# Output projections of two softmax attentions worked by head halves

## The chip, the core and the metric

The kernel runs on one core of a Trainium2 chip. The metric is the device time of one execution in microseconds (us). TensorE (PE in the profile; its weight loads are PEld) multiplies matrices, ScalarE (ACT) and VectorE (DVE) do the elementwise work, GpSimd (POOL) a few masks and rotations, and the queue of SyncE (SP) issues the transfers of the weights.

## What is computed

Batch 1, 256 rows of width 1024. Twelve stages follow one another: feed-forward, stick-breaking attention, two feed-forwards, a latent attention ("mla"), a feed-forward; then an mLSTM, an MLP, a gated projection ("ple"), a sliding-window attention with sinks ("swa"), an MLP and a last "ple". The change touches the ends of "mla" and "swa". Both are softmax attentions with 16 heads of width 64, whose joined output goes through a 1024 x 1024 matrix:

```python
# mla                                             # swa
scores = jnp.where(mask, scores, -jnp.inf)        # m = max(scores, sink)
p = jax.nn.softmax(scores, axis=-1)               # e = exp(scores - m)
o = einsum('bhqk,bkhd->bqhd', p, v)               # probs = e / (sum(e) + exp(sink - m))
return merge_blocks(o) @ w_out                    # return out @ w_o + b_o
```

After mla, the root-mean-square norm of the projection is added to `x` and the next feed-forward normalises `x`; after swa, `x` times a constant plus the projection is layer-normed.

## The kernel before

Rows lie in two tiles of 128 (`T` = 2). All weights stream through in **units** of 1 MB, of which the kernel has 258. The SP queue loads unit u into one of two raw buffers (`load`, L326) as soon as `unit_ready` says that unit u - 2 has been split. ACT copies it to a rounded high part (`split`, L1046), DVE subtracts to get the low part (L1361); high and low parts have four buffers each, so ACT's split of unit u also waits on `unit_done` until PE is through with unit u - 4. Each product is three matmuls: high x high, high x low, low x high (L532 to L534).

Everything is written out by hand, with one instruction stream for each engine. Nothing in a stream overtakes: an ACT copy that waits holds back every split behind it, and a split that comes late holds back the load of the unit two further on.

**The attention loop** (`attention`: PE L777, ACT L1225, DVE L1556). For each head h PE computes the scores (L786, L787), DVE adds the mask and takes the maxima (L1563 to L1568), ACT exponentiates (L1237), PE transposes the probabilities (`turn_probs`, L794), ACT copies them out of PSUM (`keep_probs`, L1230), and PE multiplies by the values (L804 to L806) into the PSUM tensor `acc`. PE runs two heads ahead with the scores. ACT's order is exp(h), keep_probs(h - 1). DVE divides the outputs by the sums into `scratch_rows` (`outputs`, L1593): heads 0 to 7 within the loop after the maxima of head 11, heads 8 to 15 after the last head.

**The output projection.** Once all 16 heads are divided, `turn_mixed` (L544) transposes the 256 x 1024 result with 16 PE transposes into the four banks of the PSUM tensor `wk`; each bank holds a pair of 128-column pieces. `keep_mixed` copies each pair to its high part on ACT (L1080) and its low part on DVE (L1388), and PE starts on the product as the first pair arrives. Only behind these copies stand, in the streams of ACT and DVE, the splits of four units: the last two of the projection and the first two of the next stage, N0 and N1. Two units of the projection were split before the loop.

`row_product` (L661) takes the four units of the matrix as quarters (h, c): input half h (4 of the 8 pieces) by output half c. It takes (0,0), (1,0) for all rows, and then (0,1), (1,1) row tile by row tile, so that the first row tile is ready (`result`) a quarter of the product (24 matmuls) before the end. `quarters` loads the units in that order.

**Leaving the stage.** ACT and DVE can begin on the first row tile only when `result` is up and their splits of N1 are done: `leave_rms` (L1092) after mla starts on ACT with a table load and a square (L1057), `leave_norm` (L1756) after swa on DVE with two multiply-adds (L1762). Then PE transposes the new `x` (L558 or L560) and starts on N0.

Of the kernel before, what the change touches and what calls it, by code (L numbers as in the profile page):

```python
# [26 lines left out]
P = 128  # L27
# [64 lines left out]
def build(nc, a, out):  # L92
    ctx = ExitStack()
    with ctx:
# [220 lines left out]

        def diagonal(ap):
            return ap.rearrange("p (b n) -> p b n", n=P)[:, 0:3:2, :]
# [3 lines left out]
        def _(sp):  # L321
# [30 lines left out]

            def columns(U, w, col, n):
                w = col_units(w[:, col:col + n * GW])
                for j in range(n):
                    load(U + j, w[j], 8, GW)
# [10 lines left out]
            for s, (name, U, n) in enumerate(plan):  # L367
# [157 lines left out]
        def _(pe):  # L525
# [12 lines left out]
            def turn_mixed(o):  # L538


                for t in range(T):
                    pe.wait_ge(mixed, T * o + t + 1)
# [5 lines left out]
                mix_fresh[0] = o  # L548

# [134 lines left out]

            def ffn(U, H, turn_second, between):
# [91 lines left out]
            def attention(sm, qT, kT, v):  # L777
# [32 lines left out]
                for h in range(HEADS):  # L810
# [3 lines left out]
                    if h:  # L814
                        values(h - 1)
                values(HEADS - 1)
# [7 lines left out]
            def mla_stage(U, turn_second):  # L824
# [49 lines left out]
                attention(mla_s, mla_qT, lambda h: mla_kT[:, h, :], lambda h, t: mla_v[:, t, h * HD:(h + 1) * HD])  # L874
# [77 lines left out]
            def swa_stage(U, turn_second):  # L952
# [15 lines left out]
                attention(swa_s, swa_qT, lambda h: swa_kT[:, h // group, :],  # L968
# [26 lines left out]
            for s, (name, U, n) in enumerate(plan):  # L995
# [33 lines left out]
                if name in ("mla", "mlstm", "swa"):  # L1029
# [6 lines left out]
        def _(act):  # L1036
# [188 lines left out]
            def attention(sm, sink):  # L1225
# [7 lines left out]
                for h in range(HEADS):  # L1233
# [13 lines left out]
            def mla_stage(U):  # L1247
# [21 lines left out]
                attention(mla_s, False)  # L1269
# [30 lines left out]
            def swa_stage(U):  # L1300
# [3 lines left out]
                attention(swa_s, True)  # L1304
# [5 lines left out]
            for s, (name, U, n) in enumerate(plan + [(None, TOTAL, 0)]):  # L1310
# [24 lines left out]
                if name == "mla":  # L1335
                    mla_stage(U)
# [5 lines left out]
                if name == "swa":  # L1342
                    swa_stage(U)
# [9 lines left out]
        def _(dve):  # L1353
# [30 lines left out]
            def keep_mixed(o):  # L1384

                for b in range(KD // 2):
                    dve.wait_ge(mix_high, KD // 2 * o + b + 1)
                    V.tensor_tensor(xTl[:, 2 * b:2 * b + 2, :].rearrange("p k s -> p (k s)"), wk[:, b, :],  # L1388
# [167 lines left out]
            def attention(sm, scale, bias, sink, mixed_before):  # L1556
# [26 lines left out]
                def outputs(c):  # L1583
# [8 lines left out]
                    for t in range(T):  # L1592
# [3 lines left out]
                        if c:  # L1596
                            ins.then_inc(mixed, 1)

                for h in range(HEADS):
# [3 lines left out]
                    if h == 11:  # L1603
                        outputs(0)
                outputs(1)

            def mla_stage(U, outs):
# [35 lines left out]
                attention(mla_s, MLA_W ** -0.5, causal, False, outs)  # L1643
# [88 lines left out]
            def swa_stage(U, outs, nv):  # L1732
# [21 lines left out]
                attention(swa_s, HD ** -0.5, window, True, outs)  # L1754
# [101 lines left out]
            for s, (name, U, n) in enumerate(plan + [(None, TOTAL, 0)]):  # L1856
# [34 lines left out]
                if name in ("mla", "mlstm", "swa"):  # L1891
                    keep_mixed(outs)
# [18 lines left out]
```

## Time and profile before

| | us |
| --- | --- |
| Device time, median of 3 runs | 1779.45 |
| Lowest and highest of them | 1778.5, 1780.82 |
| Device time of the profiled execution | 1777.46 |
| Its span, first to last instruction | 1775.7 |
| PE busy | 1680.2 (95% of the span) |
| PE weight loads busy | 1518.0 (85%) |
| DVE busy | 961.9 (54%) |
| ACT busy | 777.4 (44%) |

The profiled execution took 1777.46 us, of which 1775.7 lie between the first and the last instruction; the difference of 1.8 us lies around the span. All places in the trace below are microseconds from the span's start. PE is busy nearly throughout, so what matters at the edges of a stage is how long PE has nothing to do there, and at which clock it runs.

### The profile page before, as it was taken

Reading aid. Unit: us, or ns where it says so; the run is one execution under the profiler, and the core shown is the slowest. Engines: PE = TensorE matmul, PEld = TensorE weight load, DVE = VectorE, ACT = ScalarE, POOL = GpSimd, SP = SyncE. Lnnn points to the kernel's source line nnn. Section 1 sums busy time; section 2 is a strip of 40 time slices with the busy share of each in tenths; the row PEclk is TensorE's granted clock in tenths of the full one; section 3 lists DMA queues with packets and bytes.
Section 4 is the critical chain, followed back from the end, with each engine's and each line's share of the span. In section 5 each row is a group of like instructions: output and inputs, shape, how many; then the busy total and the mean of one; then the engine's idle time right before and its main releaser. Section 6 shows DMA issues by size and latency. Waiting matters only on the chain.

```text
span 1775.7 us, 24258 instructions
## 1 busy us (share of the span) xinstructions
PE 1680.2 (95%) x10586; PEld 1518.0 (85%) x10586; DVE 961.9 (54%) x1022; ACT 777.4 (44%) x938; POOL 51.0 (3%) x120
## 2 busy tenths in 40 slices
PE   7999998999999999968999999898999889889998
PEld 7999897799999999857899988878998767789986
DVE  5544554454445544556654455565555664655556
ACT  5444534454435444536543444234444434344442
POOL 1000000100000000020000001000000010000000
PEclk9999998999999999989999998989999995799999
DMA  7655363046554655430465545345556440266652
GB/s 228 213 190 190 131 214 119 25 154 213 187 171 153 213 190 182 138 107 17 162 212 187 190 152 182 104 131 191 188 190 196 148 166 1 95 202 190 188 197 72
DMA packets 187720, 283.07 MB, mean 159 GB/s; under 512 B 5672, under 2 KB 142495, under 8 KB 187487
## 3 DMA queue, kind: packets, MB, share of 16 engines
q1 hardware_dynamic: 184702, 271.29, 46.3%
q0 software_dynamic: 2912, 10.24, 1.8%
q8 instruction: 83, 1.36, 0.3%
q14 instruction: 23, 0.18, 0.0%
HBM read 280.46 MB, written 1.05 MB: 159 GB/s over the span
## 4 chain that ended last, share of the span: by engine, by line
PE 82%; DVE 8%; DMA 4%; ACT 4%; issue 1%; POOL 1%; SPq 0%; DVEq 0%; ACTq 0%; POOLq 0%
PE wk L534 13%; PE wk L532 13%; PE wk L533 13%; PE acc L532 12%; PE acc L533 11%; PE acc L534 11%; DVE weights_low L1361 3%; ACT weights_high L1046 2%; PE wk L794 1%; PE wk L787 1%; DMA weights_raw<-ffn_w_in_dram 1%; DMA weights_raw<-mlp_w_up_dram 1%; DMA weights_raw<-mlp_w_down_dram 1%; PE wk L786 1%; PE wk L748 1%
## 5 line engine op out<-in xcount | busy, mean ns | idle before, releaser
L1361 DVE TENSOR_TENSOR weights_low<-weights_raw,weights_high 128x2048 fp32r<-128x2048 f32 x258 | 592.1, 2299 | 564.7 <-ACT weights_high L1046 564.7
L1046 ACT ACTIVATE weights_high<-weights_raw 128x2048 fp32r<-128x2048 f32 x258 | 492.7, 1912 | 263.3 <-PE acc L534 79.2
L532 PE MATMUL wk<-turned_high,weights_high 128*128 128x256 f32 x1936 | 548.2, 283 | 0.0
L534 PE MATMUL wk<-turned_high,weights_low 128*128 128x256 f32 x1936 | 547.8, 283 | 0.0
L533 PE MATMUL wk<-turned_low,weights_high 128*128 128x256 f32 x1936 | 547.8, 283 | 0.0
L532 PEld LDWEIGHTS wk<-turned_high,weights_high 128*128 128x128 f32 x1936 | 371.4, 192 | 3.1 <-issue 0.3
L533 PEld LDWEIGHTS wk<-turned_low,weights_high 128*128 128x128 f32 x1936 | 371.4, 192 | 2.5
L534 PEld LDWEIGHTS wk<-turned_high,weights_low 128*128 128x128 f32 x1936 | 371.4, 192 | 0.0
L532 PE MATMUL acc<-weights_high,hidden_high 128*128 128x512 f32 x616 | 243.0, 394 | 12.1 <-DVE hidden_low L1483 12.1
L533 PE MATMUL acc<-weights_low,hidden_high 128*128 128x512 f32 x616 | 242.0, 393 | 0.0
L534 PE MATMUL acc<-weights_high,hidden_low 128*128 128x512 f32 x616 | 241.2, 392 | 0.0
L532 PE MATMUL acc<-weights_high,turned_high 128*128 128x512 f32 (+2 forms) x556 | 203.3, 366 | 14.5 <-DVE turned_low L1379 5.5
L533 PE MATMUL acc<-weights_low,turned_high 128*128 128x512 f32 (+2 forms) x556 | 199.6, 359 | 0.0
L534 PE MATMUL acc<-weights_high,turned_low 128*128 128x512 f32 (+2 forms) x556 | 199.2, 358 | 0.0
L532 PEld LDWEIGHTS acc<-weights_high,hidden_high 128*128 128x128 f32 x616 | 117.0, 190 | 35.1 <-DVE hidden_low L1483 12.7
L1143 ACT ACTIVATE hidden_high<-hidden 128x512 fp32r<-128x512 f32 x68 | 43.0, 632 | 234.5 <-DVE hidden L1457 234.5
L534 PEld LDWEIGHTS acc<-weights_high,hidden_low 128*128 128x128 f32 x616 | 116.6, 189 | 25.0
L532 PEld LDWEIGHTS acc<-weights_high,turned_high 128*128 128x128 f32 x556 | 108.8, 196 | 34.2 <-issue 8.5
L533 PEld LDWEIGHTS acc<-weights_low,hidden_high 128*128 128x128 f32 x616 | 117.0, 190 | 21.8
L1140 ACT ACTIVATE hidden<-wk 128x512 f32<-128x512 f32 x68 | 40.6, 597 | 204.3 <-PE wk L534 204.2
L534 PEld LDWEIGHTS acc<-weights_high,turned_low 128*128 128x128 f32 x556 | 108.5, 195 | 14.5
L533 PEld LDWEIGHTS acc<-weights_low,turned_high 128*128 128x128 f32 x556 | 108.9, 196 | 13.5
(270 smaller groups left out, 1177.2 us busy)
## 6 DMA issues: line engine op xcount, KB each, us to landing
weights_raw<-ffn_w_in_dram SPq DMA_DIRECT2D x88, 1024.0 KB, 5.1
weights_raw<-ffn_w_out_dram SPq DMA_DIRECT2D x44, 1024.0 KB, 4.9
weights_raw<-mlp_w_up_dram SPq DMA_DIRECT2D x32, 1024.0 KB, 5.5
weights_raw<-mlp_w_down_dram SPq DMA_DIRECT2D x32, 1024.0 KB, 4.9
weights_raw<-sb_w_in_dram SPq DMA_DIRECT2D x12, 1024.0 KB, 5.1
weights_raw<-a_w_in_dram SPq DMA_DIRECT2D x12, 1024.0 KB, 5.1
weights_raw<-ple_w_gate_dram SPq DMA_DIRECT2D x8, 1024.0 KB, 5.0
weights_raw<-sb_w_out_dram SPq DMA_DIRECT2D x4, 1024.0 KB, 4.9
```

The source lines that it names most:

```text
L532: nc.tensor.matmul(dst, lh, rh, start=first, stop=False)
L533: nc.tensor.matmul(dst, lh, rl, start=False, stop=False)
L534: return nc.tensor.matmul(dst, ll, rh, start=False, stop=last)
L748: nc.tensor.matmul(z[:, 0:S], neg_tri[:, :], sp[:, 0:S], start=False, stop=False, skip_group_check=True)
L786: nc.tensor.matmul(s[:, 0:P], qT[:, h, 0:P], kT(h)[:, 0:P], start=True, stop=True)
L787: nc.tensor.matmul(s[:, P:QB], qT[:, h, P:S], kT(h), start=True, stop=True).then_inc(sm["scores_ready"], 1)
L794: mm = nc.tensor.transpose(wk[:, 2 + h % 2, b * P:(b + 1) * P], hid[:, h % 3, b * P:(b + 1) * P], ident[:, :])
L1046: A(whi[:, u % RING, :], raw[:, u % RAW, :], ACT.Copy).then_inc(high_ready, 1)
L1140: A(hid[:, buffer, :], wk[:, bank, :], func).then_inc(act_ready, 1)
L1143: A(hTh[:, buffer].rearrange("p k s -> p (k s)"), hid[:, buffer, :], ACT.Copy).then_inc(hidden_high, 1)
L1361: V.tensor_tensor(wlo[:, u % RING, :], raw[:, u % RAW, :], whi[:, u % RING, :].bitcast(F32), ALU.subtract).then_inc(unit_ready, 1)
```

## The change

For mla and swa the projection is worked by input halves, which are head halves. The units come in the order (0,0), (0,1), (1,0), (1,1) (`by_rows`). Pieces 0 to 3 (heads 0 to 7) are transposed within the loop, after the values of head 12 (`turn_half(name, 0)`), into two banks of `acc` that the outputs of heads 0 to 7 have left. ACT makes their high parts after keep_probs(13), ahead of the exponential of head 15; DVE makes the low parts after the maxima of head 15, ahead of `outputs(1)`. `out_product` then takes unit (0,0) right after the values of head 15, after it transposes pieces 4 to 7 (heads 8 to 15), takes (0,1), and at last (1,0) and (1,1) row tile by row tile. The semaphore `mixed` now counts both halves. The mLSTM stage keeps the old order.

```diff
+        MIXED_AT = {"mla": 0, "mlstm": 2 * T, "swa": 3 * T}
+
+        def mix_bank(name, b):
+
+            return wk[:, b, :] if name == "mlstm" else acc[:, b, 0:BANK] if b < 2 else wk[:, b - 2, :]
...
+            def by_rows(U, w):
+
+                w = quarter_units(w)
+                for h in range(2):
+                    for c in range(2):
+                        load(U + 2 * h + c, w[h, c], 4, BANK)
...
-                    quarters(U + 5, a["mla_w_out"][0])
+                    by_rows(U + 5, a["mla_w_out"][0])
...
-                    quarters(U + 6, a["b_w_o_2"][0])
+                    by_rows(U + 6, a["b_w_o_2"][0])
...
+            def turn_half(name, c):
+
+                for t in range(T):
+                    pe.wait_ge(mixed, MIXED_AT[name] + T * c + t + 1)
+                    for k in range(4 * c, 4 * c + 4):
+                        at = (k % 2) * S + t * P
+                        mm = nc.tensor.transpose(mix_bank(name, k // 2)[:, at:at + P], xn[:, t, k * P:(k + 1) * P],
+                                                 ident[:, :])
+                        if t == T - 1 and k % 2:
+                            mm.then_inc(mix_turned, 1)
...
+            def out_product(U, name, o):
+
+                mix_fresh[0] = o
+                for c in range(2):
+                    wait_unit(U + c)
+                    for t in range(T):
+                        mm = row_tile(U + c, acc[:, t, c * BANK:(c + 1) * BANK], 0, t, BANK)
+                    mm.then_inc(unit_done, 1)
+                    if c == 0:
+                        turn_half(name, 1)
+                for t in range(T):
+                    for c in range(2):
+                        if t == 0:
+                            wait_unit(U + 2 + c)
+                        mm = row_tile(U + 2 + c, acc[:, t, c * BANK:(c + 1) * BANK], 4, t, BANK)
+                        if t == T - 1:
+                            mm.then_inc(unit_done, 1)
+                    if t == 0:
+                        mm.then_inc(result, 1)
...
                     turn_probs(h)
                     if h:
                         values(h - 1)
+                    if h == HEADS - 3:
+                        turn_half(name, 0)
                 values(HEADS - 1)
...
-            def keep_mixed(o):
-
-                for b in range(KD // 2):
+            def keep_mixed(name, o, pairs):
+
+                for b in pairs:
                     act.wait_ge(mix_turned, KD // 2 * o + b + 1)
-                    A(xTh[:, 2 * b:2 * b + 2, :].rearrange("p k s -> p (k s)"), wk[:, b, :], ACT.Copy).then_inc(mix_high, 1)
+                    A(xTh[:, 2 * b:2 * b + 2, :].rearrange("p k s -> p (k s)"), mix_bank(name, b),
+                      ACT.Copy).then_inc(mix_high, 1)
...
                     if h:
                         keep_probs(h - 1)
+                    if h == HEADS - 2:
+                        keep_mixed(name, o, range(2))
...
-                    keep_mixed(outs)
+                    keep_mixed(name, outs, range(0 if name == "mlstm" else 2, KD // 2))
...
-                        if c:
-                            ins.then_inc(mixed, 1)
+                        ins.then_inc(mixed, 1)
...
                     if h == 11:
                         outputs(0)
+                keep_mixed(name, o, range(2))
                 outputs(1)
```

ACT's stream around the end of the mla loop (L1237 exponential, L1230 keep_probs, L1080 high parts of the transposed result, L1046 splits, L1057 the first square of `leave_rms`), before:

```order
L1230 ACTIVATE probs_turned<-wk 128x384 [waits mla_out_ready,mla_probs_turned]
L1237 ACTIVATE hidden,attention_stat<-hidden,attention_stat 128x128 [waits mla_max_ready]
L1237 ACTIVATE hidden,attention_stat<-hidden,attention_stat 128x256
L1230 ACTIVATE probs_turned<-wk 128x384 [waits mla_out_ready,mla_probs_turned] x2
L1080 ACTIVATE turned_high<-wk 128x512 [waits mixed_turned] x4
L1046 ACTIVATE weights_high<-weights_raw 128x2048 [waits unit_done,unit_landed_0]
L1046 ACTIVATE weights_high<-weights_raw 128x2048 [waits unit_done,unit_landed_1]
L1046 ACTIVATE weights_high<-weights_raw 128x2048 [waits unit_done,unit_landed_0]
L1046 ACTIVATE weights_high<-weights_raw 128x2048 [waits unit_done,unit_landed_1]
L1094 ACT_TABLE_LOAD
L1057 ACTIVATE scratch_rows,stat<-acc 128x1024 [waits result_ready]
```

The same place after (L1287, L1280, L1129, L1095 and L1106 are the same operations):

```order
L1280 ACTIVATE probs_turned<-wk 128x384 [waits mla_out_ready,mla_probs_turned]
L1129 ACTIVATE turned_high<-acc 128x512 [waits mixed_turned] x2
L1287 ACTIVATE hidden,attention_stat<-hidden,attention_stat 128x128 [waits mla_max_ready]
L1287 ACTIVATE hidden,attention_stat<-hidden,attention_stat 128x256
L1280 ACTIVATE probs_turned<-wk 128x384 [waits mla_out_ready,mla_probs_turned] x2
L1129 ACTIVATE turned_high<-wk 128x512 [waits mixed_turned] x2
L1095 ACTIVATE weights_high<-weights_raw 128x2048 [waits unit_done,unit_landed_0]
L1095 ACTIVATE weights_high<-weights_raw 128x2048 [waits unit_done,unit_landed_1]
L1095 ACTIVATE weights_high<-weights_raw 128x2048 [waits unit_done,unit_landed_0]
L1095 ACTIVATE weights_high<-weights_raw 128x2048 [waits unit_done,unit_landed_1]
L1144 ACT_TABLE_LOAD
L1106 ACTIVATE scratch_rows,stat<-acc 128x1024 [waits result_ready]
```

Two of the four copies moved ahead of the exponential of head 15; the other two stayed where all four were, ahead of the four splits.

PE's stream from the values of head 14 (L804 to L806) over the transposes (L544) to the product (L532 to L534), before:

```order
L804 MATMUL acc<-work,probs_turned 128x64 [waits mla_probs_kept]
L805 MATMUL acc<-work,probs_turned 128x64
L806 MATMUL acc<-work,probs_turned 128x64
L804 MATMUL acc<-work,probs_turned 128x64 [waits mla_probs_kept]
L805 MATMUL acc<-work,probs_turned 128x64
L806 MATMUL acc<-work,probs_turned 128x64
L544 MATMUL wk<-identity,scratch_rows 128x128 [waits mixed]
L544 MATMUL wk<-identity,scratch_rows 128x128 x7
L544 MATMUL wk<-identity,scratch_rows 128x128 [waits mixed]
L544 MATMUL wk<-identity,scratch_rows 128x128 x7
L532 MATMUL acc<-weights_high,turned_high 128x512 [waits mixed_turned_kept,unit_ready]
L533 MATMUL acc<-weights_low,turned_high 128x512
```

After, PE from the values of head 12 to the transposed probabilities of head 14 (L569 is `turn_half`):

```order
L848 MATMUL acc<-work,probs_turned 128x64 [waits mla_probs_kept]
L849 MATMUL acc<-work,probs_turned 128x64
L850 MATMUL acc<-work,probs_turned 128x64
L569 MATMUL acc<-identity,scratch_rows 128x128 [waits mixed]
L569 MATMUL acc<-identity,scratch_rows 128x128 x3
L569 MATMUL acc<-identity,scratch_rows 128x128 [waits mixed]
L569 MATMUL acc<-identity,scratch_rows 128x128 x3
L838 MATMUL wk<-identity,hidden 128x128 [waits mla_probs_kept,mla_probs_ready]
L838 MATMUL wk<-identity,hidden 128x128 x2
```

And PE from the values of head 15 into unit (0,0), and from its last matmuls over the second half of the transposes into unit (0,1):

```order
L848 MATMUL acc<-work,probs_turned 128x64 [waits mla_probs_kept]
L849 MATMUL acc<-work,probs_turned 128x64
L850 MATMUL acc<-work,probs_turned 128x64
L545 MATMUL acc<-weights_high,turned_high 128x512 [waits mixed_turned_kept,unit_ready]
L546 MATMUL acc<-weights_low,turned_high 128x512
L547 MATMUL acc<-weights_high,turned_low 128x512
```

```order
L546 MATMUL acc<-weights_low,turned_high 128x512
L547 MATMUL acc<-weights_high,turned_low 128x512
L569 MATMUL wk<-identity,scratch_rows 128x128 [waits mixed]
L569 MATMUL wk<-identity,scratch_rows 128x128 x3
L569 MATMUL wk<-identity,scratch_rows 128x128 [waits mixed]
L569 MATMUL wk<-identity,scratch_rows 128x128 x3
L545 MATMUL acc<-weights_high,turned_high 128x512 [waits mixed_turned_kept,unit_ready]
L546 MATMUL acc<-weights_low,turned_high 128x512
```

Eight transposes moved into the loop; the other eight moved from ahead of the product to behind its first 24 matmuls.

## Rows read from the trace of the kernel before

**Rows 1.** The page, 40 equal slices: TensorE's granted clock in tenths.

```profile
PEclk9999998999999999989999998989999995799999
```

**Rows 2.** Timeline, end of the mla loop (start us, duration us, engine, line, what).

```profile
831.49 0.39 PE L806 MATMUL acc<-work,probs_turned 128*128 128x64 f32 x2
...
832.20 0.40 ACT L1237 ACTIVATE hidden<-hidden,attention_stat 128x128 f32<-128x128 f32 x1 [0.42 <-DVE attention_stat L1568]
...
833.24 0.55 PE L794 MATMUL wk<-identity,hidden 128*128 128x128 f32 x3 [0.42 <-ACT hidden L1237]
...
836.33 1.97 PE L544 MATMUL wk<-identity,scratch_rows 128*128 128x128 f32 x16 [1.07 <-DVE scratch_rows L1593]
837.67 2.07 ACT L1080 ACTIVATE turned_high<-wk 128x512 fp32r<-128x512 f32 x4 [3.35 <-PE wk L544]
...
839.14 0.47 PE L532 MATMUL acc<-weights_high,turned_high 128*128 128x512 f32 x1 [0.85 <-DVE turned_low L1388]
...
839.60 3.74 ACT L1046 ACTIVATE weights_high<-weights_raw 128x2048 fp32r<-128x2048 f32 x2
```

**Rows 3.** Chain that ended last, then timelines of all engines and of PE: leaving mla.

```profile
841.57 4.51 DVE weights_low L1361 x2
846.09 6.83 DMA weights_raw<-ffn_w_in_dram
...
854.88 1.28 ACT L1094
...
856.18 1.03 ACT L1057 ACTIVATE scratch_rows<-acc 128x1024 f32<-128x1024 f32 x1
...
860.78 0.39 PE L534 MATMUL acc<-weights_high,turned_low 128*128 128x512 f32 x1
862.12 2.05 PE L558 MATMUL wk<-rms_scales,x_rows 128*128 128x128 f32 x16 [0.96 <-DVE rms_scales L1402]
864.74 0.36 PE L532 MATMUL acc<-weights_high,turned_high 128*128 128x256 f32 x1 [0.56 <-DVE turned_low L1379]
```

**Rows 4.** Timeline, end of the swa loop.

```profile
1509.33 0.40 ACT L1237 ACTIVATE hidden<-hidden,attention_stat 128x128 f32<-128x128 f32 x1 [0.18 <-DVE attention_stat L1571]
...
1509.59 0.85 PE L794 MATMUL wk<-identity,hidden 128*128 128x128 f32 x3
...
1511.40 0.85 PE L794 MATMUL wk<-identity,hidden 128*128 128x128 f32 x3
...
1515.99 3.68 PE L544 MATMUL wk<-identity,scratch_rows 128*128 128x128 f32 x16 [1.28 <-DVE scratch_rows L1593]
...
1520.34 3.74 ACT L1046 ACTIVATE weights_high<-weights_raw 128x2048 fp32r<-128x2048 f32 x2
```

**Rows 5.** Chain that ended last, then PE's timeline: leaving swa.

```profile
1526.84 7.56 DMA weights_raw<-mlp_w_up_dram
...
1538.58 1.23 DVE x_rows L1762
...
1541.78 0.39 PE L534 MATMUL acc<-weights_high,turned_low 128*128 128x512 f32 x1
1546.78 1.97 PE L560 MATMUL wk<-identity,x_rows 128*128 128x128 f32 x8 [4.61 <-DVE x_rows L1781]
```

**Rows 6.** Stretches: L787 in both loops (us; PE, PEld; clock; DMA), then all engines.

```profile
812.00:828.00 16.00, 5.83 (x20) 2.78 (x19) 1.00 0.00 1
1470.00:1500.00 30.00, 8.89 (x17) 4.89 (x18) 0.50 0.00 0
...
1520.00:1521.00 1.00, 1.00 (x4) 0.83 (x5) 1.00 (x3) 1.00 (x2) 0.00 (x0) 0.79 0.00 0
```

**Rows 7.** PE's timeline where its clock is the lower one.

```profile
8.31 3.65 PE L558 MATMUL wk<-rms_scales,x_rows 128*128 128x128 f32 x16 [0.86 <-DVE rms_scales L1402]
...
776.94 0.63 PE L534 MATMUL acc<-weights_high,turned_low 128*128 128x512 f32 x1
777.37 0.63 PE L532 MATMUL acc<-weights_high,turned_high 128*128 128x512 f32 x1
```

More of the change, by code:

```diff
@@ L541, in turn_mixed @@
                 for t in range(T):
-                    pe.wait_ge(mixed, T * o + t + 1)
+                    pe.wait_ge(mixed, MIXED_AT["mlstm"] + t + 1)
                     for k in range(KD):
@@ L775, in sb_stage, with attention @@
                 row_product(U + 12, lambda t, c: acc[:, t, c * BANK:(c + 1) * BANK], last=True)
-            def attention(sm, qT, kT, v):
+            def attention(name, sm, qT, kT, v):
                 def scores(h):
@@ L873, in mla_stage @@
                 pe.wait_ge(mla_s["v_kept"], 1)
-                attention(mla_s, mla_qT, lambda h: mla_kT[:, h, :], lambda h, t: mla_v[:, t, h * HD:(h + 1) * HD])
+                attention("mla", mla_s, mla_qT, lambda h: mla_kT[:, h, :], lambda h, t: mla_v[:, t, h * HD:(h + 1) * HD])
             def turn_heads(sm, f0, rows, heads, width, shift=0):
@@ L967, in swa_stage @@
                 group = HEADS // KV_HEADS
-                attention(swa_s, swa_qT, lambda h: swa_kT[:, h // group, :],
+                attention("swa", swa_s, swa_qT, lambda h: swa_kT[:, h // group, :],
                           lambda h, t: swa_kv[:, t, (KV_HEADS + h // group) * HD:(KV_HEADS + h // group + 1) * HD])
@@ L1028, in _ @@
                     ple_stage(U, n, turn_second)
-                if name in ("mla", "mlstm", "swa"):
+                if name in ("mla", "swa"):
+                    out_product(U + STAGE_UNITS[name] - 4, name, outs)
+                    outs += 1
+                if name == "mlstm":
                     turn_mixed(outs)
@@ L1223, in keep_fills, with attention @@
                             "p (e s) -> p e s", e=2), ACT.Copy).then_inc(sm["fill_a"], 1)
-            def attention(sm, sink):
+            def attention(name, o, sm, sink):
                 def keep_probs(h):
@@ L1245, in attention, with mla_stage @@
                 keep_probs(HEADS - 1)
-            def mla_stage(U):
+            def mla_stage(U, o):
                 split_to(U + 5)
@@ L1268, in mla_stage @@
                 keep_fills(mla_s, range(10, 18), 2, mla_qT, MLA_W)
-                attention(mla_s, False)
+                attention("mla", o, mla_s, False)
             def mlstm_stage(U):
@@ L1298, in mlstm_stage, with swa_stage @@
                 A(ml_half, ml_var, ACT.Sqrt, bias=eps[:, 2:3]).then_inc(ml["dev_ready"], 1)
-            def swa_stage(U):
+            def swa_stage(U, o):
                 split_to(U + 8)
@@ L1303, in swa_stage @@
                 keep_fills(swa_s, range(2, 10), 0, swa_qT, HD, 2)
-                attention(swa_s, True)
+                attention("swa", o, swa_s, True)
             m = hidden = norms = opened = outs = 0
@@ L1335, in _ @@
                 if name == "mla":
-                    mla_stage(U)
+                    mla_stage(U, outs)
                 if name == "mlp":
@@ L1342, in _ @@
                 if name == "swa":
-                    swa_stage(U)
+                    swa_stage(U, outs)
                 if name == "ple":
@@ L1382, in keep_turned, with keep_mixed @@
                         ins.then_inc(turned_kept, 1)
-            def keep_mixed(o):
-                for b in range(KD // 2):
+            def keep_mixed(name, o, pairs):
+                for b in pairs:
                     dve.wait_ge(mix_high, KD // 2 * o + b + 1)
-                    V.tensor_tensor(xTl[:, 2 * b:2 * b + 2, :].rearrange("p k s -> p (k s)"), wk[:, b, :],
+                    V.tensor_tensor(xTl[:, 2 * b:2 * b + 2, :].rearrange("p k s -> p (k s)"), mix_bank(name, b),
                                     xTh[:, 2 * b:2 * b + 2, :].rearrange("p k s -> p (k s)").bitcast(F32),
@@ L1642, in mla_stage @@
                 dve.wait_ge(bias_ready, 3)
-                attention(mla_s, MLA_W ** -0.5, causal, False, outs)
+                attention("mla", outs, mla_s, MLA_W ** -0.5, causal, False)
             def mlstm_stage(U):
@@ L1753, in swa_stage @@
                 chain.link(V.tensor_scalar(minus_sinks[:, :], sinks[:, :], -1.0, None, ALU.mult))
-                attention(swa_s, HD ** -0.5, window, True, outs)
+                attention("swa", outs, swa_s, HD ** -0.5, window, True)
             def leave_norm(s, U, norms, nv, bias, m):
@@ L1891, in _ @@
                 if name in ("mla", "mlstm", "swa"):
-                    keep_mixed(outs)
+                    keep_mixed(name, outs, range(0 if name == "mlstm" else 2, KD // 2))
                     outs += 1
```

2 lines of the change are left out of this document (1 added, 1 removed).

## The prediction

> **What bounds the kernel now.** I read the page's slices first: TensorE's granted clock is 1.0 nearly everywhere and falls to 0.5 and 0.7 in two slices [rows 1]. Then the timelines at the ends of the two loops, and the chain that ended last for leaving each stage.
>
> At the end of mla, PE finishes the values of head 15 at 835.26 (the transposes begin at 836.33, after 1.07 us idle) and starts the product at 839.14: a hole of 3.9 us, half of it transposes, 16 in 1.97 us, 0.123 each [rows 2]. The 96 matmuls of the product run from 839.14 to 861.17, 0.2295 us each [rows 2, 3]. This hole is what the change fills.
>
> But what sets the start of the next stage is not the product. The chain goes over DVE's low parts of the last two units (841.57 to 846.08), the transfer of N1 (846.09, 6.83 us), ACT's split, a table load of 1.28 us from 854.88, and the square at 856.18 [rows 3]. The first row tile of the product was ready after 72 matmuls, at 839.14 + 72 x 0.2295 = 855.7, half a microsecond before. In swa the same chain is later still: DVE's low parts end at 1526.84, N1 takes 7.56 us, and DVE begins on the first tile's residual at 1538.58 [rows 5], while that tile was ready some 24 matmuls before PE's end at 1542.17, at 1536.7. So both exits hang on the moment at which ACT starts the two held-back splits: 839.60 [rows 2] and 1520.34 [rows 4].
>
> **The change at the end of mla.** The two copies and eight transposes in the loop come first. The values of head 12 end at 831.88. Six transposes later (0.74, and 0.11 until ACT sees them) ACT can start, at 832.73; it makes two copies at 0.52 each (four took 2.07 [rows 2]) and is free at 833.77. The exponential of head 15 stands behind them and ran at 832.20: it is 1.57 us late. PE waited for it already (0.42 us idle ahead of 833.24), so the end of the loop is late by the same 1.57: 836.83. DVE's two low parts lie between the maxima of head 15 and its wait for head 15's values, where it idles; they cost nothing.
>
> Then unit (0,0): 24 matmuls, 5.51 us, from 836.93 to 842.44. Only now come the other eight transposes; six of them and 0.11 give 843.3, two copies 844.35. ACT's two held-back splits stand behind these copies, as they did behind the four: they start at 844.35 instead of 839.60, **4.75 us late**. Nothing on ACT or DVE lies between them and the loads of N0 and N1, so loads, splits, table load and square all move by 4.75; the transfers keep their length, since the two follow each other at the same distance. PE itself has its units in time: the low part of (1,0) is due at about 848.6, and PE asks for it after (0,1), at 842.44 + 0.98 + 5.51 = 848.9. PE ends at 836.93 + 96 x 0.2295 + 0.98 = 859.94 instead of 861.17, 1.2 us earlier, and waits until 862.12 + 4.75 = 866.9 for the scaled transposes.
>
> That is 6.9 us of idleness where there was 1.0. In the exit of swa 4.6 us of it let the clock fall: eight transposes took 1.97 us there, as long as sixteen in mla [rows 2, 5]. So I count the lower clock here. The eight scaled transposes then take 3.65 / 2.05 of their time (the kernel's start has them at 3.65 [rows 7], this exit at 2.05 [rows 3]), and the first matmul, which came 2.62 us after their start, comes 3.65 us after it: 1.03 us. The clock came back about 4.4 us after PE resumed at the end of swa (transposes from 1515.99; mean 0.79 between 1520 and 1521, so the rise is near 1520.4 [rows 4, 6]), which leaves 0.75 us of matmuls at half speed, 0.38 us. Sum for mla: 4.75 + 1.03 + 0.38 = **6.2 us**. Without the fall of the clock it is 4.75.
>
> On that return of the clock the Trainium skill (TensorE: Matmul & The Clock Gate, Part 4: PE-mode transpose) says otherwise: transposes don't count as activity that lifts the clock. The row speaks against it, as 16 transposes and one or two matmuls preceded the rise at 1520.4. By the page the 4.4 us would begin at the first matmul, half of them lost, 2.2 instead of 0.38, and the total would be 1.8 higher.
>
> **The change at the end of swa.** PE's clock is at its lower level, 1.2 GHz (0.5), in this loop, and at 2.4 GHz in mla's; 8.5 heads take 30 us here, 10 heads 16 us there [rows 6]. Transposes take 0.23 (16 in 3.68 [rows 4]). PE is the bound of this loop, so eight transposes after the values of head 12 (they start at 1509.59, where the transposes of head 14 were) cost 1.84. ACT's copies start at 1509.59 + 6 x 0.23 + 0.11 = 1511.1 and end at 1512.1; the exponential of head 15, 1.0 long, ran at 1509.33 and now ends at 1513.1, while PE wants it at 1511.40 + 1.84 = 1513.24. It fits just. The loop ends at 1514.71 + 1.84 = 1516.55.
>
> Unit (0,0) now meets the lower clock, under which the transposes of all pieces lay before. The nearest matmuls at that clock follow each other by 0.43 [rows 7]. If the clock returns 4.4 us after this dense work begins, as before, 10.3 matmuls run cold and 13.7 warm, 7.54 us in all. From 1516.65 that is 1524.2; six transposes and 0.11: 1525.05; two copies: 1526.1. The splits start there instead of at 1520.34: **5.75 us late**, and the exit, which hung on them with 2 us to spare against the product, moves by all of it. The bounds of this number: no cold matmul, 3.7; the whole unit and its transposes cold (24 x 0.43, 6 x 0.23), 9.1. I take the 4.4 us, since it was measured at this very place.
>
> **The rest** is worth nothing: the same matmuls, transposes, copies and bytes; `by_rows` swaps two loads that were made long before; the mLSTM stage keeps its order. In the following stages PE is the bound and the shifted loads keep their lead, so nothing is given back.
>
> **Sum** on the profiled execution: 1777.46 + 6.2 + 5.75 = 1789.4. The median of the runs lies 2.0 above that execution, so 1779.45 + 11.95 = **1791.4**.
>
> **Rivals.** (a) The splits are not what the exits wait for, and PE's end is. Then mla gains 1.2 us, swa 1542.17 - (1516.65 + 7.54 + 0.98 + 72 x 0.2295) = 0.5 us: 1777.8, no change. It decides at the slack between the product's first tile and the last split; that is negative in both exits already (0.5 and 2 us), which speaks against it. 7%. (b) The clock. The swa loop runs at the lower level from its first heads on; all later work shifts by some 6 us against whatever grants it, and if the loop stayed at the upper level, 16 heads would take 16 x (3.53 - 1.60) = 31 us less: about 1760, faster. It decides in the thin start of that loop. For it: mla's loop, which is like it, stays up. Against: nothing in the change touches that start, and three runs agree within 2.3 us. 5%. (c) Clock kinder: up at once in unit (0,0) and no fall at mla's exit, 4.75 + 3.7: 1787.9, and 1786.3 if the exponential of head 15 is hidden after all. 15%. (d) Clock harsher: 9.1 in swa and up to 2.2 more in mla: 1796 to 1797. 13%. The forecast itself 60%.
>
> **How the numbers follow.** (c) and (d) bound the unknown clock, and the forecast lies between them: 1785 to 1797 leaves out (a), (b) and a little beyond. A measurement of this kernel tells about 0.2%, 3.6 us, from no change. Faster is (b), 5%; no change is (a) with a remnant of (c), 8%; slower the rest, 87%.
>
> **What would show it.** Right: the exponential of head 15 in mla waits about 1.6 us for two copies; in both stages ACT sits idle for some 6 us until the second transposes, with the splits behind; the table load after mla starts about 4.8 us later against the loop's start; PE idles near 7 us before the next stage, its clock at 0.5 afterwards; swa's unit (0,0) shows matmuls at 0.43. Wrong: the splits end as early as before, because ACT gets the second half's transposes sooner; N1 lands faster, so that the later load costs less; or the swa loop shows a granted clock of 1.0.

## The result and the profile after

| | before | after |
| --- | --- | --- |
| Device time, median of 9 runs each (us) | 1779.45 | 1789.03 |
| Lowest and highest | 1777.78, 1783.87 | 1784.34, 1790.25 |
| Profiled execution, its span | 1777.46, 1775.7 | 1784.34, 1782.6 |
| Busy PE, PEld, DVE, ACT | 1680.2, 1518.0, 961.9, 777.4 | 1680.0, 1517.7, 962.1, 778.0 |

The changed kernel is slower: ratio 1.0042, interval 1.0033 to 1.0052. This ratio and those below are taken over all runs against the kernel before on the same chip; they are not quotients of two medians. The busy times agree within 0.6 us, so the 6.9 us between the two spans is time in which engines waited. Where it lies, the table loads on ACT tell. Four of them, before and then after, stand where mla's loop begins, behind mla's exit, where swa's loop begins, and behind the MLP that follows swa:

```profile
805.47 1.28 ACT L1232 ACT_TABLE_LOAD   x1
875.21 1.28 ACT L1154 ACT_TABLE_LOAD   x1
1458.15 1.28 ACT L1232 ACT_TABLE_LOAD   x1
1730.67 1.28 ACT L1114 ACT_TABLE_LOAD   x1
```

```profile
805.96 1.28 ACT L1282 ACT_TABLE_LOAD   x1
879.70 1.28 ACT L1204 ACT_TABLE_LOAD   x1
1462.08 1.28 ACT L1282 ACT_TABLE_LOAD   x1
1737.57 1.28 ACT L1164 ACT_TABLE_LOAD   x1
```

The profiled execution stood 0.49 us late where mla's loop begins and 4.49 us late where the next stage is under way: 4.0 us in and behind mla. It stood 3.93 late where swa's loop begins and 6.90 after the MLP behind it: 3.0 us. These two stretches are called the mla section and the swa section below. The rest is nearly even. Where a comparison below is net, or counted from the stage's start, the lateness that the stage starts with is taken off: 0.49 in mla, 3.93 in swa.

**End of mla, after.** ACT's timeline (start us, duration us, engine, line, what, idle time before and what ended it); it answers to [rows 2] and [rows 3].

```profile
833.06 1.08 ACT L1129 ACTIVATE turned_high<-acc 128x512 fp32r<-128x512 f32 x2 [0.79 <-PE acc L569]
834.03 0.40 ACT L1287 ACTIVATE hidden<-hidden,attention_stat 128x128 f32<-128x128 f32 x1
...
843.31 1.09 ACT L1129 ACTIVATE turned_high<-wk 128x512 fp32r<-128x512 f32 x2 [7.17 <-PE wk L569]
844.28 3.72 ACT L1095 ACTIVATE weights_high<-weights_raw 128x2048 fp32r<-128x2048 f32 x2
...
856.68 1.92 ACT L1095 ACTIVATE weights_high<-weights_raw 128x2048 fp32r<-128x2048 f32 x1 [0.99 <-DMA weights_raw<-ffn_w_in_dram]
858.61 1.28 ACT L1144 ACT_TABLE_LOAD   x1
859.91 1.02 ACT L1106 ACTIVATE scratch_rows<-acc 128x1024 f32<-128x1024 f32 x1
```

PE's timeline of the same stretch:

```profile
832.20 1.04 PE L569 MATMUL acc<-identity,scratch_rows 128*128 128x128 f32 x8
...
835.07 0.55 PE L838 MATMUL wk<-identity,hidden 128*128 128x128 f32 x3 [0.88 <-ACT hidden L1287]
...
836.88 0.48 PE L545 MATMUL acc<-weights_high,turned_high 128*128 128x512 f32 x1
...
842.46 1.03 PE L569 MATMUL wk<-identity,scratch_rows 128*128 128x128 f32 x8
...
865.85 3.63 PE L582 MATMUL wk<-rms_scales,x_rows 128*128 128x128 f32 x16 [5.98 <-DVE rms_scales L1454]
869.23 0.36 PE L545 MATMUL acc<-weights_high,turned_high 128*128 128x256 f32 x1
```

PE starts the product at 836.88, 2.3 us earlier than the 839.14 of [rows 2]. But ACT then sits idle for 7.17 us, with the two splits behind the copies that it waits for. They start at 844.28 instead of 839.60, and from there the chain of before runs over the same engines. Its two pieces that matter (start us, us, what):

```profile
846.24 4.50 DVE weights_low L1413 x2
...
850.76 5.90 DMA weights_raw<-ffn_w_in_dram
```

The square that opened the exit at 856.18 [rows 3] comes at 859.91. PE, through with the product, idles 5.98 us where it idled 0.96, and runs its eight scaled transposes (16 matmuls in the row, two for each) in 3.63 us where they took 2.05: the clock has fallen to 1.2 GHz, from 862.4 to 869.2. It is back when the matmuls begin.

**End of swa, after**: PE's timeline, then ACT's, then DVE's. It answers to [rows 4] and [rows 5].

```profile
1513.35 1.91 PE L569 MATMUL acc<-identity,scratch_rows 128*128 128x128 f32 x8
...
1519.05 0.48 PE L545 MATMUL acc<-weights_high,turned_high 128*128 128x512 f32 x1
...
1524.60 1.03 PE L569 MATMUL wk<-identity,scratch_rows 128*128 128x128 f32 x8
...
1553.06 1.97 PE L584 MATMUL wk<-identity,x_rows 128*128 128x128 f32 x8 [11.04 <-DVE x_rows L1833]
```

```profile
1525.45 1.09 ACT L1129 ACTIVATE turned_high<-wk 128x512 fp32r<-128x512 f32 x2 [7.15 <-PE wk L569]
1526.42 3.72 ACT L1095 ACTIVATE weights_high<-weights_raw 128x2048 fp32r<-128x2048 f32 x2
```

```profile
1544.87 2.48 DVE L1814 SCALAR_TENSOR_TENSOR x_rows<-x_rows,row_vectors 128x1024 f32<-128x1024 f32 x2
```

The same picture: 7.15 us of idle ACT, the splits 6.08 us later by the clock on the wall and 2.15 us later against the stage's start. DVE opens the exit at 1544.87 instead of 1538.58, net 2.36; the 0.2 more is N1's transfer, 7.79 us instead of the 7.56 of [rows 5].

One thing is not as forecast. The second transposes take 1.03 us, not 1.84, and unit (0,0) runs from 1519.05 to 1524.60, all of it at 2.4 GHz. The stretches (us, busy time of PE, PEld, DVE, ACT, POOL, then the granted clock) show where the clock came back:

```profile
1516.00:1517.00 1.00, 1.00 (x7) 1.00 (x7) 0.79 (x2) 1.00 (x5) 0.00 (x0) 0.50 0.00 0
1517.00:1518.00 1.00, 1.00 (x8) 1.00 (x8) 0.00 (x0) 0.49 (x3) 0.00 (x0) 0.64 0.00 0
1518.00:1519.00 1.00, 1.00 (x10) 0.93 (x9) 0.00 (x0) 0.30 (x1) 0.00 (x0) 1.00 0.00 0
```

It rose near 1517.7, in the loop, 4.4 us after the eight transposes began.

### The profile page after: what moved, and what is told of

Same layout as the page of the kernel before. It is cut to its first block, busy times and chain, and to the rows that moved or that the text cites. A ratio compares the mean times of both kernels' runs of the same rounds, so it can differ in the third digit from the quotient of the medians.

```text
span 1782.6 us, 24260 instructions
## 1 busy us (share of the span) xinstructions
PE 1680.0 (94%) x10586; PEld 1517.7 (85%) x10586; DVE 962.1 (54%) x1022; ACT 778.0 (44%) x938; POOL 51.1 (3%) x120
## 4 chain that ended last, share of the span: by engine, by line
PE 82%; DVE 8%; DMA 4%; ACT 3%; issue 1%; POOL 1%; SPq 0%; DVEq 0%; ACTq 0%; POOLq 0%
PE wk L547 13%; PE wk L545 13%; PE wk L546 13%; PE acc L545 12%; PE acc L546 12%; PE acc L547 12%; DVE weights_low L1413 3%; ACT weights_high L1095 2%; DMA weights_raw<-ffn_w_in_dram 1%; PE wk L838 1%; PE wk L831 1%; DMA weights_raw<-mlp_w_up_dram 1%; PE wk L830 1%; DMA weights_raw<-mlp_w_down_dram 1%; PE wk L582 1%
## 5 line engine op out<-in xcount | busy, mean ns | idle before, releaser
L1095 ACT ACTIVATE weights_high<-weights_raw 128x2048 fp32r<-128x2048 f32 x258 | 492.8, 1912 | 259.4 <-PE acc L547 82.4
```

The source lines that it names most:

```text
L1095: A(whi[:, u % RING, :], raw[:, u % RAW, :], ACT.Copy).then_inc(high_ready, 1)
```

## The experiments

My theory (A): in both exits the next stage waits for two splits that stand behind the second copies in ACT's and DVE's streams, and the change moves those copies behind unit (0,0). The rivals, as the expectations name them: one of the two stages alone makes the loss (C), or the working by halves is itself slower, whatever the splits do (D). On the clock in swa, F: it is the eight transposes in the loop that bring it back there.

**The changed kernel again, beside each half of the change.** `mla_only` keeps the old order in swa, `swa_only` in mla:

```diff
-                    by_rows(U + 6, a["b_w_o_2"][0])
+                    quarters(U + 6, a["b_w_o_2"][0])
...
-                    if h == HEADS - 3:
+                    if h == HEADS - 3 and name == "mla":
                         turn_half(name, 0)
...
-                if name in ("mla", "swa"):
+                if name == "mla":
```

(and the same conditions on ACT and DVE; `swa_only` is its mirror image.)

> The changed kernel unaltered, to learn why its nine times fall into two groups, 1784.3 to 1785.4 and 1789.0 to 1790.3 us. Theory A (held-back splits): ACT's splits of the last two units of each projection start 3.7 to 4.2 us late in mla, and 2.2 us late in swa in the profiled execution, whose clock came back inside the swa loop; in executions of the upper group it comes back only in unit (0,0), which I predicted at 5.75. Then the two groups differ in swa alone, and a profile of the upper group shows TensorE at 0.5 in unit (0,0). Rival B: the groups have nothing to do with the change and lie in another stage.

> The change for mla alone; swa as before. Theory A: 4 to 6 us over the kernel before in every execution (4.0 in the profiled one up to the next table load, 6.2 as predicted), in one group of times, since no clock is in doubt in the mla loop. Rival B (two groups from elsewhere): the times split into two groups 5 us apart here too. Rival C (the cost is all in swa): within 1 us of before.

> The change for swa alone; mla as before. Theory A: 3 us over before where the clock returns in the loop, 6 to 8 where it returns in unit (0,0), so possibly two groups of times. Rival C: all of the 9.6 us.

| | median, us | ratio to before | mla section | swa section |
| --- | --- | --- | --- | --- |
| before on this chip | 1781.19 | | | |
| after_again | 1788.28 | 1.0032 (1.0022 to 1.0043) | +4.1 | +2.9 |
| mla_only | 1785.22 | 1.0027 (1.0016 to 1.0038) | +6.0 | +0.5 |
| swa_only | 1783.22 | 1.0010 (1.0001 to 1.0018) | -0.2 | +1.6 |

The sections are read from one trace each, against the trace of before. Each half is slower by itself and only where it is made, so C falls. The differences of the medians, 4.0 and 2.0 us, make 6.1 of the 7.1 of both; swa's 2.0 is a third less than the 3 us that A expected. The 2 us that `mla_only`'s mla section has over the other two: its splits start where after's do, counted from the stage's start, but its table load comes 1.0 later, behind a later N1, and its clock is low for 10.2 us at the exit instead of 6.8, another 1.0.

**The splits ahead of the second copies**, `splits_first`, the same edit on ACT and on DVE:

```diff
                 if name in ("mla", "mlstm", "swa"):
+                    if name != "mlstm":
+                        split_to(U + STAGE_UNITS[name])
                     keep_mixed(name, outs, range(0 if name == "mlstm" else 2, KD // 2))
```

> The changed kernel, but after the loops of mla and swa ACT and DVE split the last two units of the projection before they copy the second half of the transposed result, so that the loads of the next stage no longer wait for the transposes. Theory A: the cost goes. In mla the exit then hangs on the first row tile, 72 matmuls and 16 transposes after the loop's start of the product, about 1.6 us earlier than before; in swa DVE's two multiply-adds are done when the tile comes, about 4.9 us earlier: 1771 to 1776 us, faster than the kernel before. Rival D (the late exponential of head 15 and the transposes in the loop are the cost, 1.6 and 1.8 us): 1782 or more, still slower than before.

Measured: 1771.91 us (1769.14 to 1772.95), ratio to before 0.9943 (0.9928 to 0.9957). It beats both kernels, and it is 16.4 us under `after_again`. Its ACT timeline at the end of mla, and the scaled transposes on PE:

```profile
837.26 3.71 ACT L1095 ACTIVATE weights_high<-weights_raw 128x2048 fp32r<-128x2048 f32 x2
844.50 1.09 ACT L1129 ACTIVATE turned_high<-wk 128x512 fp32r<-128x512 f32 x2 [3.54 <-PE wk L569]
...
855.62 1.03 ACT L1106 ACTIVATE scratch_rows<-acc 128x1024 f32<-128x1024 f32 x1 [2.12 <-PE acc L547]
```

```profile
861.56 2.05 PE L582 MATMUL wk<-rms_scales,x_rows 128*128 128x128 f32 x16 [0.54 <-DVE rms_scales L1456]
```

The splits fill ACT's idle time while PE is busy with unit (0,0). What ends the wait for the square is now PE's product (2.12 us), no longer a split: the exit hangs on TensorE, PE idles 0.54 us and its clock stays up. In swa (ACT, then DVE, then PE):

```profile
1514.79 3.71 ACT L1095 ACTIVATE weights_high<-weights_raw 128x2048 fp32r<-128x2048 f32 x2
```

```profile
1534.45 2.48 DVE L1816 SCALAR_TENSOR_TENSOR x_rows<-x_rows,row_vectors 128x1024 f32<-128x1024 f32 x2
```

```profile
1542.64 1.96 PE L584 MATMUL wk<-identity,x_rows 128*128 128x128 f32 x8 [4.09 <-DVE x_rows L1835]
```

PE idles 4.09 us there instead of 11.04, and its clock is low for 3.4 us instead of 13.7. The sections are 2.1 and 5.4 us shorter than in before. A holds and D falls: the halves and the earlier splits together are worth some 9 us.

**The same edit in the kernel before**, `before_splits_first`, to see whether the halves are needed for that gain.

> The kernel before with one edit: after the loops of mla and swa ACT and DVE split the last two units of the projection before they copy the transposed result; projection, transposes and their places as before. Theory A (the exits hang on the two held-back splits): the loads of N0 and N1 start about 4 us earlier in both exits; mla gains little (its exit was only 0.5 us behind the first row tile, and the copies now start about 0.5 late), swa about 4.4 us, since DVE's two multiply-adds are then done when the tile comes: 1774 to 1777 us. Rival E (the gain of splits_first needs the change by head halves): no change against before.

Measured: 1785.34 us (1778.34 to 1788.94) against 1779.7, ratio 1.0027 (1.0017 to 1.0037). I expected a gain of 3 to 6 us; it is a loss. Rival E was nearer, that the gain needs the halves, though it expected no change. DVE's timeline at the end of mla, then PE's:

```profile
837.77 4.48 DVE L1363 TENSOR_TENSOR weights_low<-weights_raw,weights_high 128x2048 fp32r<-128x2048 f32 x2
842.17 2.48 DVE L1390 TENSOR_TENSOR turned_low<-wk,turned_high 128x512 fp32r<-128x512 f32 x4
```

```profile
843.00 0.77 PE L532 MATMUL acc<-weights_high,turned_high 128*128 128x512 f32 x1 [3.73 <-DVE turned_low L1390]
```

The low parts of the two units now stand ahead of the low parts of the transposed result, and without halves PE has nothing else to do: it starts the product at 843.00 instead of 839.14 [rows 2], after 3.73 idle us, and in a stretch of 1.2 GHz (842.3 to 849.1). I had looked at ACT's stream and not at DVE's. By the trace the loss is mla's alone: the mla section is 5.5 us longer than in before, the swa section 2.0 us shorter, although there too the product waits (2.01 us of idle PE). So on the whole neither edit gains alone, and in mla the half product is the cover under which the splits can go first. In swa the reordering may be worth something by itself; a kernel with that alone was not run.

**Later copies of the first half**, `splits_first_late_copies`: `splits_first` with ACT's two copies one head later, so that the exponential of head 15 is not behind them.

```diff
-                    if h == HEADS - 2:
+                    if h == HEADS - 1:
                         keep_mixed(name, o, range(2))
```

> splits_first, with ACT's two copies of the first half behind the exponential of head 15 and keep_probs(14) instead of ahead of them. My term of 1.57 us for the late exponential: in mla the values of head 15 end about 1.6 us earlier, but the second early copy may come after unit (0,0) is wanted, so 1 to 1.5 us are gained in mla; in swa the exponential comes back ahead and the loop ends 0 to 1 us earlier. 1769 to 1771 us. Rival: nothing, if unit (0,0) waits for the copies by as much as the exponential is earlier: 1771 to 1773.

Measured: 1771.94 us (1770.8 to 1773.96), ratio 0.9957 (0.9945 to 0.9970). In the trace the mla section is 0.6 us and the swa section 1.0 us shorter than in `splits_first`; the medians, from different chips, don't differ, and the two ratios overlap, with 0.9957 the smaller gain. So the 1769 to 1771 that I expected did not come, and the rival's 1771 to 1773 did. In these traces the late exponential costs at most about a microsecond in each stage; the runs show no gain.

**The second transposes still later**, `turn_later`: behind unit (0,1) instead of (0,0).

```diff
                 for c in range(2):
+                    if c:
+                        pe.wait_ge(mixed, MIXED_AT[name] + 2 * T)
                     wait_unit(U + c)
...
-                    if c == 0:
+                    if c == 1:
                         turn_half(name, 1)
```

> The changed kernel with the transposes of the second half behind unit (0,1) instead of behind unit (0,0), so ACT's copies and the held-back splits come another 5.5 us later, at equal work. Theory A: each exit moves by 5.5 us or a little more (PE also waits for the unit (1,0)): 1797 to 1801 us. Rival D (the loop is the cost, not the splits): under 1792.

Measured: 1797.94 us (1795.51 to 1798.91), ratio 1.0100 (1.0087 to 1.0113). ACT at the end of mla:

```profile
848.24 1.08 ACT L1131 ACTIVATE turned_high<-wk 128x512 fp32r<-128x512 f32 x2 [12.61 <-PE wk L569]
849.21 3.71 ACT L1097 ACTIVATE weights_high<-weights_raw 128x2048 fp32r<-128x2048 f32 x2
```

ACT's idle time grows from 7.17 to 12.61, by the length of one unit (5.5), and the sections are 5.7 and 5.8 us longer than in after. The delay of the splits comes back nearly one for one, as A says. Not all of it is spent at the exit: the two splits are the projection's own last units, and PE now waits within the product too, in mla for the low part of unit (1,0):

```profile
853.50 0.80 PE L545 MATMUL acc<-weights_high,turned_high 128*128 128x512 f32 x1 [5.08 <-DVE weights_low L1415]
```

The scaled transposes behind it wait 3.95 us instead of 5.98.

**The first transposes of swa behind its loop**, `swa_turn_behind`, made from `swa_only`:

```diff
-                    if h == HEADS - 3 and name == "swa":
-                        turn_half(name, 0)
                 values(HEADS - 1)
+                if name == "swa":
+                    turn_half(name, 0)
```

> swa_only with the transposes of the first half behind the values of head 15, ACT's two copies behind keep_probs(15): no transposes in the loop. Theory F (the eight dense transposes in the loop bring TensorE's clock back 3 to 4 us later, still in the loop, and so give back what they take): here the clock comes back after the loop, near the unit (0,0), the held-back splits start 5 to 5.5 us later than before instead of 2.6, and the time is 2 to 3 us above swa_only's 1783.2: 1785 to 1787. Rival G (the clock would have come back there anyway): the loop is 1.8 us shorter, and the time 0 to 2 us below swa_only.

Measured: 1785.84 us (1784.67 to 1787.31), ratio 1.0035 (1.0023 to 1.0047), against 1.0010 for `swa_only`. PE's timeline and a stretch of it, then two stretches of `swa_only`:

```profile
1516.96 1.92 PE L569 MATMUL acc<-identity,scratch_rows 128*128 128x128 f32 x8
...
1519.95 0.77 PE L545 MATMUL acc<-weights_high,turned_high 128*128 128x512 f32 x1 [1.08 <-DVE turned_low L1440]
...
1523.00:1524.00 1.00, 1.00 (x5) 0.78 (x4) 0.00 (x0) 0.00 (x0) 0.00 (x0) 0.94 0.00 0
```

```profile
1514.00:1515.00 1.00, 1.00 (x7) 1.00 (x6) 0.00 (x0) 0.18 (x1) 0.00 (x0) 0.53 0.00 0
1515.00:1516.00 1.00, 1.00 (x10) 0.95 (x9) 0.55 (x1) 1.00 (x3) 0.00 (x0) 1.00 0.00 0
```

With the transposes behind the loop, and 1.08 us of idle PE behind them, the clock rises near 1523.1, 3.2 us into the product, so that unit (0,0) meets the lower clock as the forecast of the change had it. With them in the loop it rises near 1514.9, 3.7 us ahead of it. The held-back splits start 5.9 us later than in before, counted from the stage's start, against 2.6 in `swa_only`. F holds, and G, which expected no loss against `swa_only`, falls: the two intervals don't meet.

**Why the times of the changed kernel spread.** They lay at 1784 to 1786 or at 1788 to 1791, and both traces were of the lower kind. The expectation of `after_again` put the difference into swa alone. `swa_only` does not bear that out: its twelve times lie at 1781.0 to 1785.4 without a gap of 1 us, while those of `mla_only` spread from 1782.4 to 1791.8, where one group was expected. Two more executions of the unaltered kernel:

> The changed kernel unaltered, one look. Its times have fallen into two groups, about 1784 to 1786 and 1788 to 1791 us; both traces so far are of the lower one. If this execution is of the upper group, its trace, laid beside after's, shows in which stage the 5 us lie: by one theory a stage whose matmuls run one more stretch at 1.2 GHz (a low stretch of the granted clock that after does not have), by the other a pair of transfers that lands later with the clock alike.

> The same changed kernel once more, unaltered, one look, for the same question: if it falls at 1788 us or above, one theory expects a further stretch at 1.2 GHz in one stage that accounts for some 3 to 5 us, the other a later landing of a transfer with the same clock. If it falls at 1784 to 1786 us, the question stays open.

They took 1786.95 and 1787.74 us, neither in the upper group. Yet their traces show what adds to the time. Stretches from 305 to 308, in an early stage that the change doesn't touch, in after and in after_c:

```profile
305.00:308.00 3.00, 3.00 (x16) 2.29 (x17) 1.32 (x3) 1.83 (x4) 0.61 (x2) 1.00 0.00 0
```

```profile
305.00:308.00 3.00, 3.00 (x11) 1.97 (x10) 1.45 (x3) 1.35 (x3) 0.41 (x1) 0.50 0.00 0
```

and from 870 to 872, behind mla, in after and in after_d:

```profile
870.00:872.00 2.00, 2.00 (x19) 2.00 (x18) 1.88 (x4) 1.94 (x2) 0.00 (x0) 1.00 0.00 0
```

```profile
870.00:872.00 2.00, 2.00 (x12) 2.00 (x11) 1.66 (x5) 1.77 (x4) 0.00 (x0) 0.50 0.00 0
```

In after_c a low stretch that ends at 302.6 in after lasts until about 308.3, and that section is 2.3 us longer. In after_d the one behind mla ends at 872.5 instead of 869.2, and the section is 1.9 us longer, 0.7 of it before the table load (N1 split later) and 1.2 after it, by the clock. So the longer low stretches account for 2.3 of the 2.6 us that after_c has over after, and for 1.2 of the 3.4 of after_d; the rest of after_d is spread over several stages. No trace of the upper group was caught. What is on record for each run is its mean granted clock: 0.9576 on the average of the nine executions of the lower group, 0.9551 of the twelve of the upper. By an estimate from these means, the upper group ran some 9 us longer at 1.2 GHz, which at a busy PE costs up to 4.5 us, against the 4.7 us between the groups. That makes longer low stretches the likely cause; in which stage they lie is not shown.

## Why the prediction was right, and where its sizes were off

The forecast was 1791.4, the median 1789.03; 11.95 us were expected and 9.6 measured. Part of this closeness is luck, as the last step of the account shows. The direction came out as it was reasoned: both exits hang on the splits, ACT waits some 7 us for the second transposes, PE gains 2.3 us at the start of the product and loses more at its end. Rival (a), the splits not being the bound, would have given no change; `splits_first` and `turn_later` show that they were, since their times follow the splits in both directions (1771.91 and 1797.94 us). Rival (b) did not occur in any trace: the loop of swa stayed at 1.2 GHz up to the new transposes.

**Mla: 6.2 predicted, 4.0 in the trace.** The splits were to be 4.75 us late and were 4.19 (844.28 - 839.60 - 0.49). The exponential of head 15 was 1.34 late (834.03 - 832.20 - 0.49) instead of 1.57, and the product followed the loop 0.3 closer; unit (0,0) and the second copies took what was reckoned. Then a step failed that I had put in half a sentence, "the transfers keep their length": N1 took 5.90 us instead of the 6.83 of [rows 3], which gave back 0.93, so that the square was 3.24 late. What makes the length of a transfer that follows another at the same distance differ by a microsecond, no run settles; in `mla_only`, with the same order in mla, N1 is split 3.91 us behind N0, in after 2.91. The fall of the clock came as forecast. From the first scaled transpose to the first matmul it took 3.38 us (865.85 to 869.23) where it had taken 2.62; that is 0.76, where 1.03 was reckoned, and the 0.38 of cold matmuls were nothing, since the clock came back as they began. In after_d and `mla_only`, where it stayed low for 10.2 us, they were there, and more than that: 1.9 and 1.75 us were lost behind the table load, where the forecast had 1.41.

**Swa: 5.75 predicted, 2.15 at the splits, 3.0 in the section.** The step that failed is where the clock comes back. I took the 4.4 us that the dense work had needed before, and let dense work begin at unit (0,0). It begins with the eight transposes: rise at 1517.7, 4.4 us after 1513.35. Its start was wrong by my own row, which had counted transposes as dense work behind the loop. That 4.4 us came out again in after is luck: in the traces of `swa_only`, `splits_first`, `splits_first_late_copies` and `turn_later` the rise came 1.6 to 2.0 us after the transposes in the loop began. Hence the rest of the loop was not at half speed: the product started at 1519.05, net 1515.12, not 1516.65, and unit (0,0) took 5.55 us instead of 7.54. That is 3.5 of the 3.6 us by which the splits were earlier than forecast. It was the half of rival (c) that I had given 15% together with a second condition; the other half, no fall at mla's exit, did not occur in after. Against this the last low stretch, behind swa, lasted 13.7 us instead of 6.8, which I had not reckoned, and took 0.6 back: PE worked 5.6 us of it at 1.2 GHz behind its 11.04 us of idleness, where it had worked 4.3 in before.

**The other stages.** They were to give nothing, and on the profiled execution they add -0.1 us. But the median of the runs lies 4.7 above that execution, not 2.0. This hides the error: 7.0 us in the two sections by the trace, 9.6 by the medians. The ratio 1.0042 over all runs is 7.5 us (5.9 to 9.2), nearer to the trace. The sum of the two sections was 5 us too large, and it is the five of nine executions in the upper group that bring the median within 2.4 us of the forecast. That part is luck. A sum made against one execution is exposed to which of the clock's patterns that execution had.

**What the transposes do to the clock.** The clock's return in swa is told by the rows above. With the eight transposes in the loop it rose before the first matmul of the product in all eight traces that have them: by 1.3 to 1.5 us in the four of the changed kernel, by 3.1 to 3.7 in `swa_only`, `turn_later`, `splits_first` and `splits_first_late_copies`. In the four without them it rose 0.5 to 3.5 us after that matmul: 0.5 and 1.4 us where PE idled 0.2 us between transposes and product (before and `mla_only`), 3.2 and 3.5 where it idled 1.1 and 2.0 (`swa_turn_behind` and `before_splits_first`). In `swa_only` PE had done nothing but transposes between 1513.30 and the rise at 1514.9. The Trainium skill (TensorE: Matmul & The Clock Gate, Part 4: PE-mode transpose) has transposes not counting as activity that lifts the clock. The traces of 4-byte transposes with no idle PE behind them speak against it; the last two, with idle PE behind the transposes, do not decide. I should have followed the row all the way instead of for the starting point alone.

## What to carry to other kernels

When a product is cut so that its first half can start early, look at what stands in each in-order stream behind the copies that the cut delays: ACT idled 7.2 us and DVE 5 us here with the splits queued behind one wait, and the loads of the next stage hung on those splits. Move such work ahead of the wait in every stream at once, and only where TensorE has something to do meanwhile: here the reordering without the cut cost 0.3%, the cut without it 0.4%, and both together gained 0.6%. Check the last engine of the chain too, since the loss of the reordering alone came from DVE's order, where I had read only ACT's.

## What was not expected of the hardware

- Eight 128 x 128 transposes of 4-byte values, back to back, in a loop that had run at 1.2 GHz for 46 to 50 us, were followed by 2.4 GHz within 1.6 to 4.4 us in all eight traces that have them. Behind the loop, with idle PE after them, it took 6.2 us (`swa_turn_behind`, eight) and 9.2 (`before_splits_first`, sixteen).
- An idle PE at a stage's exit was paid twice. After 5.98 us of it the next eight scaled transposes took 3.63 us for 2.05, while after 0.54 us of it in `splits_first` they took 2.05.
- The same program on the same input had low stretches of different lengths from one execution to the next, in stages that no edit touched: 13.7 us in after and 20.5 in after_c near 300. This moved a section of a single execution by 2.3 us there and by 1.2 behind mla (after_d), the former as much as the smaller half of the change.
